# The order of the experts: big and middling ones keyed by one common count

### What does this kernel compute?

```python
    order = jnp.argsort(eid)
    tok_s = tok[order]
    w_s = w_tok.reshape(-1)[order]
    sizes = jnp.bincount(eid, length=N_EXPERTS).astype(jnp.int32)
    xs = hf[tok_s]
    gu = lax.ragged_dot(xs, w_ei, sizes)
    gate, up = jnp.split(gu, 2, axis=-1)
    ys = lax.ragged_dot(jax.nn.silu(gate) * up, w_eo, sizes)
    y = jnp.zeros_like(hf).at[tok_s].add(ys * w_s[:, None].astype(ys.dtype))
```

### Which lines change?

In `spread_experts` the counts of big and middling experts (kinds 0 and 1) are both replaced by the larger of the two before the reciprocal is taken. Keys of small experts (kind 2) are as before.

```diff
                     then(dve.tensor_scalar(per_kind, so_far[:, :, EXPERTS - 1], 1.0, None, ALU.max))
+                    tt(per_kind[:, 0:1], per_kind[:, 0:1], per_kind[:, 1:2], ALU.max)
+                    then(dve.tensor_copy(per_kind[:, 1:2], per_kind[:, 0:1]))
                     then(dve.reciprocal(per_kind, per_kind))
                     for k in range(KINDS):
                         then(dve.scalar_tensor_tensor(so_far[:, k, :], so_far[:, k, :], k / 8192.0 - 0.5, per_kind[:, k:k + 1].to_broadcast([P, EXPERTS]),
```

### Where does the old version spend its time?

How to read it: one execution, slowest core, us unless ns; L and a number is a source line. 1 busy time by engine, 2 the same in 40 slices (tenths; PEclk the granted TensorE clock), 3 DMA queues, 4 the chain that set the end, 5 groups by cost and what they waited for, 6 DMA issues and landing times. The chain is left out here.

```text
span 3499.6 us, 49019 instructions
## 1 busy us (share of the span) xinstructions
PE 3175.5 (91%) x17509; PEld 2563.4 (73%) x17510; DVE 1237.1 (35%) x1745; ACT 967.5 (28%) x1330; POOL 1035.3 (30%) x797
## 2 busy tenths in 40 slices
PE   8999999999999998988999948889989899898970
PEld 8999999999999975667887835646557565464740
DVE  3322222100111135883112253425254444343457
ACT  4000000000000024771101124445454545354452
POOL 3444444444444310224445533111111111111110
PEclk9999999999999999999999968999999999999995
DMA  4112111222222284215435537899797989979798
GB/s 154 55 55 69 55 55 55 69 67 65 89 84 67 81 305 149 73 43 189 155 118 168 161 151 259 318 348 377 276 398 275 392 308 343 393 283 385 289 371 360
DMA packets 312562, 691.92 MB, mean 198 GB/s; under 512 B 26599, under 2 KB 155191, under 8 KB 269746
## 3 DMA queue, kind: packets, MB, share of 16 engines
q1 hardware_dynamic: 259892, 587.84, 46.3%
q10 hardware_dynamic: 36011, 64.05, 4.9%
q0 software_dynamic: 16576, 38.90, 3.2%
HBM read 666.70 MB, written 87.43 MB: 215 GB/s over the span
## 5 line engine op out<-in xcount | busy, mean ns | idle before, releaser
L295 PE MATMUL p_z<-hT_hi,p_w_hi 128*128 128x384 f32 x2256 | 756.1, 335 | 2.4 <-DVE p_xs L432 2.4
L297 PE MATMUL p_z<-hT_hi,p_w_lo 128*128 128x384 f32 x2256 | 754.3, 334 | 0.0
L296 PE MATMUL p_z<-hT_lo,p_w_hi 128*128 128x384 f32 x2256 | 754.3, 334 | 0.0
L2220 DVE TENSOR_TENSOR e_w_lo<-expert_raw,e_w_hi 128x2048 fp32r<-128x2048 f32 x160 | 365.5, 2293 | 199.1 <-ACT e_w_hi L2088 198.1
L295 PEld LDWEIGHTS p_z<-hT_hi,p_w_hi 128*128 128x128 f32 x2256 | 424.0, 188 | 2.7 <-DVE p_xs L432 2.7
L296 PEld LDWEIGHTS p_z<-hT_lo,p_w_hi 128*128 128x128 f32 x2256 | 424.1, 188 | 0.0
L297 PEld LDWEIGHTS p_z<-hT_hi,p_w_lo 128*128 128x128 f32 x2256 | 423.9, 188 | 0.0
L277 POOL TENSOR_TENSOR p_w_raw<-p_w_raw,gain 128x1024 f32<-128x1024 f32 x96 | 182.3, 1899 | 671.9 <-issue 332.5
L2088 ACT ACTIVATE e_w_hi<-expert_raw 128x2048 fp32r<-128x2048 f32 x160 | 306.4, 1916 | 243.8 <-PE e_gu L1930 129.5
L1754 POOL COPY e_gather_idx<-e_table 128x2 int32 (+1 forms) x33 | 10.2, 310 | 831.7 <-PE e_t L1861 634.4
L283 POOL TENSOR_TENSOR p_w_lo<-p_w_raw,p_w_hi 128x1024 fp32r<-128x1024 f32 x96 | 237.7, 2476 | 7.7
(11 more groups left out here) (386 smaller groups left out, 4963.4 us busy)
## 6 DMA issues: line engine op xcount, KB each, us to landing
expert_raw<-w_ei SPq DMA_DIRECT2D x256, 1024.0 KB, 10.1
expert_raw<-w_eo SPq DMA_DIRECT2D x128, 1024.0 KB, 11.5
p_w_raw<-w_in SPq DMA_DIRECT2D x96, 512.0 KB, 4.0
m_w_raw<-w_out SPq DMA_DIRECT2D x64, 512.0 KB, 4.4
d_k<-cache_k SPq DMA_DIRECT2D x8, 2048.0 KB, 14.4
d_v<-cache_v SPq DMA_DIRECT2D x8, 2048.0 KB, 10.0
rows_back<-expert_rows SPq DMA_DIRECT2D x12, 1024.0 KB, 16.2
n_x<-x SPq DMA_DIRECT2D x9, 1024.0 KB, 5.3
```

What stands on the lines that cost most here:

```text
L295: pe.matmul(out, w_hi[:, k, :], x_hi[:, xk, cols], start=(k == 0), stop=False)
L296: pe.matmul(out, w_hi[:, k, :], x_lo[:, xk, cols], start=False, stop=False)
L297: mm = pe.matmul(out, w_lo[:, k, :], x_hi[:, xk, cols], start=False, stop=(k == KT - 1))
L2220: dve.tensor_tensor(w_lo[:, s, :], raw[:, r, :], w_hi[:, s, :], ALU.subtract).then_inc(lo_done[r], 1)
```

### What were the times without the change?

| what | value |
|---|---|
| time, median of 3 runs | 3495.39 us (3494.32 to 3495.6) |
| the profiled execution's own time | 3501.31 us |
| its span in the profile | 3499.6 us |
| PE busy over the span | 3175.5 us (91%) |
| ACT busy | 967.5 us (28%) |
| DVE busy | 1237.1 us (35%) |
| experts' stretch, 2135 to 3406 us: PE busy | 1152.88 of 1271 us |
| the same stretch: DMA share, rate | 0.89, 340 GB/s |
| the same stretch: mean granted clock of PE | 0.98 |

### Faster or slower?

The kernel needs nearly the same time, 0.18% more.

| | before | after |
|---|---|---|
| median of 15 runs each | 3497.69 us (3491.75 to 3505.49) | 3504.45 us (3499.96 to 3508.22) |
| ratio, 95% interval | | 1.0018 (1.001 to 1.0025) |
| span of the profiled execution | 3499.6 us | 3500.8 us |
| PE busy over the span | 3175.5 us | 3180.3 us |

The change made the kernel slower, by 0.18% or between 6 and 7 us: little, but clear of the noise. The two profiled spans are only 1.2 us apart, because the profiled execution of before (3501.31 us) lies above the median of its kernel. So totals are taken from the timed runs here, and from the profiles only the intervals between experts.

The account below looks back on a forecast made before the run. Neither TensorE nor loads alone bound the experts' stretch; small experts waiting for weights lost time. Terms +35 - 19 - 10 = +6 us, less a few at the lead-in, gave about +2 us: 3497 us, range 3480 to 3514.

Parts of the forecast that it names:

- No change worth measuring: Whole kernel: 3497 us; chance 0.38 of within 0.2%, 0.29 of faster and 0.33 of slower by over 0.2%.
- Four small experts lose the place behind a big one: Experts' stretch: four small experts stand behind a small one instead, 34.9 us each against 26.2, +35 us.
- Four middling experts gain it: Behind big experts: four middling ones take about 37 us, two from 39.1 and two from 44.7, -4 and -15 us.
- The small experts behind those middling ones find more loaded: Behind the four moved middling experts: small ones take between 26.2 and 29.8 us, -2 to -3 each, -10 us.
- A few us saved at the lead-in: Ahead of the first big expert: one small expert fewer stands there, a few us less.
- The sum: Whole kernel: +35 - 19 - 10 = +6 us, less a few us at the lead-in, about +2 us.
- The strongest way to slower: Behind big experts: middling ones still take about 39 us and hand nothing on, small ones 29.8; +24 us, 3519 us.

### Why was the prediction right on the whole, and where a step missed?

**The main cause.** The change made the kernel 0.18% slower (3504.45 against 3497.69 us) because it gives the weights that lie loaded ahead behind a big expert to middling experts, which need them less than small ones do. An expert's weights are 12 units of 1,024 KB, 12.6 MB. A small expert (at most 64 rows) that never waits takes about 26.2 us, so it would need 480 GB/s; where small experts wait, the DMA engines are full and move 398 to 406 GB/s, the gathers and stores of rows included. A middling one (65 to 128 rows) takes 36.3 us behind a big one and needs 347 GB/s, so it keeps up without any lead, and the loads pause in it (share 0.56 in 10 us of it, 0.87 over the whole of one).

Two orders made this plain, in which only the middling experts were moved. With all six directly behind big ones (six pairs) the kernel took 3503.62 us; with two small ones between, 3495.43 us. From the first big expert to the sixth TensorE was busy 929.0 and 928.7 us, and idle 88.0 and 80.1 us. With loads cut to a sixteenth the same stretches took 941.5 and 940.9 us, 0.6 apart instead of 8.3, and the whole kernels 3405.39 and 3403.08 us, a difference that cannot be told from none. So the difference between these orders is time in which TensorE waits for weights, and not a cost of the passages from kind to kind. With loads halved the two orders were still 6.7 us apart, and TensorE still waited 15.2 against 1.3 us for a small expert's first units: beside the mean rate of the loads, the bursts at the passage from one small expert to the next count.

The kernel before lies between the two: three of its five stretches have two small experts between the big and the middling one, and two have one. With one small expert between throughout, the kernel took 3502.22 us. So before should be 3/5 of 8.2 and 2/5 of 1.4, about 5.5 us, faster than with six pairs (an estimate); timed were 4.2 us.

The traces of before and after by themselves do not show the loss: from the first expert's store to the last they take 1252.2 and 1251.7 us, as one profiled execution can lie some us from the median of its kernel. What they show is the exchange. TensorE's wait for the copies that ScalarE makes of small experts' first units grew from 23.4 to 39.2 us, and its wait for split weights, of middling and big experts, fell from 17.9 to 4.9 us. That gain and loss nearly cancel is why the change costs so little. One thing stays open: between the same stores TensorE was busy 1137.4 us before and 1142.9 after, and idle 114.8 and 108.8. So it is shown that the order with pairs loses by waiting against the order with two small ones between; how the 6.8 us against the kernel before divide into waiting and slower multiplications is not shown.

**"No change worth measuring", 3497 us, range 3480 to 3514.** The measured 3504.45 us lies in the range and within the 0.2% given as the likeliest class. But the difference, 0.18% with an interval of 0.1% to 0.25%, is one that can be measured, and it lies on the slower side. Of the 7.5 us between the forecast and the measurement, 2.3 belong to the kernel before, which 15 runs put at 3497.69 us and the first three at 3495.39.

**Four small experts lose the place behind a big one, +35 us.** Right in kind and nearly in size: in the kernel after, the five small experts behind small ones that can be read singly took 35.4, 34.3, 33.9, 33.9 and 33.3 us between stores, on average 34.2. Against 26.2 that is 4 x 8.0 = +32 us.

**Four middling experts gain it, -19 us, at about 37 us each.** Right: each of the four took 36.3 us after. They had taken 40.2, 39.1, 44.7 and 42.3 us: -21 us. (The working, 186.99 us / 842 x 164, gives 36.4 and not 37; the count of 164 stands in no row, and the middling expert of the rows has 169 multiplications between its stores.) The reason was only partly the one given. Between its stores a middling expert behind two small ones was as busy on TensorE (39.13 of 39.34 us) as one behind a big one; it was slower there at a granted clock of 0.95 against 1.00. What it did wait, 3.2 us for its first split weights, falls ahead of the store of the small expert before it.

**The small experts behind those middling ones find more loaded, -10 us.** This is the step that failed. They took 29.5, 31.0, 30.3 and 30.2 us, on average 30.3; before, small ones behind a middling one, past the lead-in, had taken 29.8, 31.0 and 30.7 us. The term is zero. The middling expert uses up weights at nearly the rate at which they come, and hands on nothing more than it did elsewhere.

**A few us saved at the lead-in.** Not shown. From the first expert's store to the first big one's the time fell from 140.7 to 102.2 us with one small expert fewer, 38.5 us, about 4 more than the 34.2 us that a small expert behind a small one takes. But in five kernels with the lead-in of before, that time was 136.1 to 141.1 us, so 4 us are within what one profiled execution differs from another.

**The sum.** As measured, the terms come to +32 - 21 + 0 = +11 us, less at most 4 at the lead-in; timed were +6.8 us between the medians. The terms are not all that changed: a small expert behind a small one, to take one, took 35.6 us on average before and 34.2 after. That the forecast of about +2 us lay near although 10 us of it failed is in part luck: the two other terms came out 3 and 2 us lower than put down, and the range of 34 us took the rest.

**The strongest way to slower, 3519 us.** This said that a middling expert behind a big one hands nothing on and itself still takes about 39 us. Half of it came true: the small expert behind the pair kept the 29.8 us it was given there, and took 30.3 on average. The other half did not: the middling one took 36.3 us.

**What else it could have been.** With the added operations kept but made to change nothing, the kernel took 3499.99 against 3499.39 us, so it is not the instructions. With the big and small experts left where they were and only the middling ones moved, it was as slow as with the change (3503.62 against 3504.45 us), so it is not the new places of the big ones. Nor is the difference between the two orders one of TensorE's granted clock: the multiplications between the big experts took as long in the slower order as in the faster one (929.0 and 928.7 us).

The Trainium skill, page "Perfetto Trace Analysis", section "Optimization Strategy", says that where the most contended engine changes over time, interleaving the regimes may help. This case's runs agree: putting two small, load-bound experts between each big and middling one was 8.2 us faster than joining the two that keep TensorE busy. With one small expert between, the gain of 1.4 us was not clear of the noise.

### What carries over to other kernels?

A full prefetch buffer is worth something only to a consumer that outruns the loads: compare bytes per time of each kind of work with the rate that the loads reach (480 and 347 against about 400 GB/s here), and try the work that is above it in the place behind the longest computation. Here work that keeps pace with the loads did better where the buffers were empty; but the whole order has to be timed, as a single small expert ahead of it did not suffice. To test whether an order costs by waiting for loads, shrink the loads until the DMA engines idle at the passages too; a mean share of 0.58, with halved loads, still hid bursts at which they were full.

### What was not expected of the hardware?

The middling expert's gain came with TensorE's granted clock. Behind two small experts, in the kernel with two small ones between, the windows of 10 us around the passage are

```profile
2544.65:2554.65 10.00, 6.31 (x29) 1.94 (x25) 3.17 (x5) 4.38 (x4) 2.21 (x3) 0.95 1.03 411
2554.65:2564.65 10.00, 10.00 (x32) 7.99 (x33) 9.04 (x4) 7.59 (x5) 1.61 (x1) 0.71 1.02 421
2564.65:2574.65 10.00, 10.00 (x45) 8.28 (x45) 8.46 (x5) 7.01 (x5) 0.00 (x0) 1.00 1.04 389
```

After 10 us in which TensorE was busy 6.31 us, the next 10, in which the middling expert begins, ran at 0.71 of the full clock, a mean between the two levels of 1.2 and 2.4 GHz, with 32 multiplications where the 10 us behind them had 45. In the timeline of TensorE two multiplications of this expert took 1.05 us up to 2559.84 and 0.62 us from 2560.58 on. So here the wait for weights was paid for once more by whoever came next. Not every wait was followed by a lower clock: in the kernel after TensorE was busy 7.46 us from 2503 to 2513, and the next 10 us ran at 1.00.

The DMA engines moved 398 to 406 GB/s over a whole small expert, and 421 GB/s in 10 us. The Trainium skill, page "DMA: Bandwidth & Descriptors", section "Where 436 GB/s comes from", gives 435 GB/s as the ceiling of the 16 ports and, as what binds transfers between HBM and SBUF, about 358 GB/s, the share of one of two cores. In this case, with the program on one core, the measurement is above the second figure and near the first.
